# Leaving 448 bytes free behind h: where the operands of a TensorE-bound kernel begin in SBUF

## Chip, cores and metric

The kernel runs on one core of a Trainium2 chip. The metric is the device time of one execution in microseconds. The time before is the median of three runs, 1344.51 us (1344.51 to 1344.74).

## What is computed

Two layers of a streaming encoder trunk over 512 tokens of width 1024, in float32. Layer 0 mixes tokens with a chunked state-space scan (Mamba-2 SSD, inner width 2048, 32 heads, 8 groups), layer 1 with a short gated convolution. Each mixer is followed by a gated feed-forward network with a depthwise convolution (hidden width 2816), and each of the four parts stands between two RMS norms with a residual.

```python
def conv_ffn(h, w_up, conv_w, conv_b, w_down):
    up = h @ w_up
    gate = causal_dwconv(up[..., :FFN_HIDDEN], conv_w, conv_b)
    val = up[..., FFN_HIDDEN:]
    return (jax.nn.silu(gate) * val) @ w_down

def reference(x, ...):
    for i in range(DEPTH):
        h = rms_norm(x, mix_pre_g[i])
        m = ssd_mixer(h, ...) if i % 2 == 0 else shortconv_mixer(h, ...)
        x = x + rms_norm(m, mix_post_g[i])
        f = conv_ffn(rms_norm(x, ffn_pre_g[i]), ...)
        x = x + rms_norm(f, ffn_post_g[i])
    return x
```

## The kernel before

Each engine has its own instruction stream, written out by hand, and semaphores join them. Matrix products run in the type float32r, the fast form of fp32 on TensorE. So that precision is kept, each operand is split into a high part (a copy rounded to float32r) and a low part (what the copy lost), and each product is three matmuls: high by high, high by low, low by high, all added up in one PSUM bank.

**Weights.** A unit is 128x1024 numbers of a weight matrix; there are 228 of them, in a fixed order (`SOURCES`). SyncE loads unit u into one of two halves of `w_raw`, ScalarE writes `w_hi` (L355) and VectorE `w_lo` (L585). `w_hi` and `w_lo` have three slots during the scan and five afterwards.

**Units.** For all products that go into a mixer or an FFN, `unit` (L858) holds a 128x128 piece of the weights stationary in the array and streams h past it: `h_hi` and `h_lo` hold the normed input turned around, 1024 channels by 512 tokens. A unit is 8 pieces by three matmuls of 512 columns (`three`, L849 to L852). The first three units behind each of the three inner boundaries are done in two halves of 256 columns (`half_unit`, L869), by the same lines.

**Projections.** For the products out of a mixer or an FFN, `project` (L891) does it the other way round: 128 tokens of the inner tiles are stationary (`y_hi`, `y_lo` behind the scan; `hid_hi`, `hid_lo` behind FFN and short convolution) and 512 columns of the weights stream past them (L911 to L913).

**Plain fp32.** The scan's own products (L1006, L1021, L1031, L1039) and all transposes (L888, L939, L1009, L1014) are plain fp32 matmuls. They come between units, behind groups and at boundaries.

**Where things lie.** SBUF tiles are given addresses in the order in which the code asks for them (L161 to L225): `x_tok`, `h_hi`, `h_lo`, then `w_raw`, the slots of `w_hi` and `w_lo`, constants and parameters, and behind them the tiles of the scan with y, or in the same place later those of the FFNs with hid. All of these take a multiple of 512 bytes per partition. Before the change all of them begin at a remainder of 128 modulo 512, and slices of whole 128-column pieces (512 bytes) keep that remainder.

Of the kernel before, what the change touches and what calls it, by code (L numbers as in the profile page):

```python
# [10 lines left out]
P = 128  # L11
# [4 lines left out]
def build(nc, x, mix_pre_g, mix_post_g, ffn_pre_g, ffn_post_g, ssd_w_in, ssd_conv_w, ssd_conv_b,  # L16
# [135 lines left out]
    with ctx:  # L152
        def sb(name, shape, dt=F32, stack=ctx):
            return stack.enter_context(nc.sbuf_tensor(name, shape, dt))
# [5 lines left out]

        x_tok = sb("x_tok", [P, C, D])  # L161
        h_hi, h_lo = sb("h_hi", [P, DT, T], F32R), sb("h_lo", [P, DT, T], F32R)
        w_raw = sb("w_raw", [P, 2, D])
        w_hi = [sb(f"w_hi{n}", [P, D], F32R) for n in range(3)]
        w_lo = [sb(f"w_lo{n}", [P, D], F32R) for n in range(3)]
# [972 lines left out]
```

## Time and profile before

| | |
|---|---|
| median of three runs | 1344.51 us |
| the profiled execution | 1345.21 us |
| its span, first to last instruction | 1343.5 us |
| TensorE busy | 1332.1 us, 99% |
| VectorE busy | 783.9 us, 58% |
| ScalarE busy | 568.9 us, 42% |
| granted TensorE clock, mean | 0.999 of full speed |

The profile is one execution, 0.7 us above the median. Busy times of TensorE are made of matmuls that overlap: each lasts longer than the step to the next, and its end is modelled. What a matmul costs in a row of matmuls is therefore read from the starts in the timeline, not from the durations.

### The profile page before, as it was taken

The page shows a single profiled execution, that of the slowest core. Times are in us where ns is not written, and L with a number is a line of the kernel's source. Part 1 is how long each engine was busy: PE and PEld are TensorE (multiplying, and loading weights), DVE is VectorE, ACT ScalarE, POOL GpSimd, SP SyncE. Part 2 cuts the span into 40 slices and gives each one's busy share as a digit, 9 for nine tenths or more (in the row PEclk, how much of TensorE's full clock was granted, in tenths as well). Part 3 has the DMA queues.
Part 4 walks back from the last instruction along what each step waited for, and adds up shares of the span by engine and source line. Part 5 has one row for each costly group of instructions (what it writes and reads, how often), then busy time and mean ns, then how long its engine had stood idle before and what let it go on. Part 6 is the DMA issues. An engine that isn't in the chain of part 4 may idle for free.

```text
span 1343.5 us, 15937 instructions
## 1 busy us (share of the span) xinstructions
PE 1332.1 (99%) x6474; PEld 1116.8 (83%) x6474; DVE 783.9 (58%) x1139; ACT 568.9 (42%) x875; POOL 24.8 (2%) x28
## 2 busy tenths in 40 slices
PE   8999999999999999999999999999999999999998
PEld 7888888888888988888888888888898888888886
DVE  4888888888525566656542265445566666654223
ACT  6666655566316434333331172222554433333112
POOL 0000000000000000000000000000000000000000
PEclk9999999999999999999999999999999999999999
DMA  4533233432331233333343313334223333333331
GB/s 144 168 101 100 86 107 111 125 111 79 108 121 55 79 96 109 99 104 96 95 125 113 101 54 94 94 98 132 70 69 105 110 94 96 102 101 126 96 108 63
DMA packets 181773, 135.70 MB, mean 101 GB/s; under 512 B 5645, under 2 KB 169893, under 8 KB 180677
## 3 DMA queue, kind: packets, MB, share of 16 engines
q1 hardware_dynamic: 181653, 134.62, 33.4%
q8 instruction: 51, 0.84, 0.3%
q14 instruction: 21, 0.17, 0.0%
q10 hardware_dynamic: 48, 0.07, 0.0%
HBM read 132.51 MB, written 2.16 MB: 100 GB/s over the span
## 4 chain that ended last, share of the span: by engine, by line
PE 98%; ACT 1%; DMA 0%; DVE 0%; SPq 0%; issue 0%; DVEq 0%; ACTq 0%
PE bank L850 22%; PE bank L852 22%; PE bank L851 22%; PE bank L913 9%; PE bank L911 9%; PE bank L912 9%; PE bank L1031 1%; PE bank L1039 1%; PE bank L888 1%; PE bank L1021 1%; PE bank L1014 1%; PE bank L1006 1%; DMA pages<-in_ssd_norm_w 0%; PE bank L1009 0%; ACT h_hi L370 0%
## 5 line engine op out<-in xcount | busy, mean ns | idle before, releaser
L850 PE MATMUL bank<-h_hi,w_hi 128*128 128x512 f32 (+1 forms) x1352 | 513.0, 379 | 0.0
L852 PE MATMUL bank<-h_lo,w_hi 128*128 128x512 f32 (+1 forms) x1352 | 510.9, 378 | 0.0
L851 PE MATMUL bank<-h_hi,w_lo 128*128 128x512 f32 (+1 forms) x1352 | 510.8, 378 | 0.0
L585 DVE TENSOR_TENSOR w_lo<-w_raw,w_hi 128x1024 fp32r<-128x1024 f32 x228 | 285.8, 1257 | 321.6 <-ACT w_hi L355 321.6
L355 ACT ACTIVATE w_hi<-w_raw 128x1024 fp32r<-128x1024 f32 x228 | 238.1, 1052 | 195.8 <-PE bank L913 172.1
L852 PEld LDWEIGHTS bank<-h_lo,w_hi 128*128 128x128 f32 x1352 | 254.3, 188 | 47.5
L851 PEld LDWEIGHTS bank<-h_hi,w_lo 128*128 128x128 f32 x1352 | 254.4, 188 | 46.6
L850 PEld LDWEIGHTS bank<-h_hi,w_hi 128*128 128x128 f32 x1352 | 254.4, 188 | 46.4
L911 PE MATMUL bank<-w_hi,hid_hi 128*128 128x512 f32 x416 | 162.4, 390 | 0.0
L913 PE MATMUL bank<-w_hi,hid_lo 128*128 128x512 f32 x416 | 161.9, 389 | 0.0
L912 PE MATMUL bank<-w_lo,hid_hi 128*128 128x512 f32 x416 | 161.8, 389 | 0.0
L913 PEld LDWEIGHTS bank<-w_hi,hid_lo 128*128 128x128 f32 x416 | 78.1, 188 | 16.2
L912 PEld LDWEIGHTS bank<-w_lo,hid_hi 128*128 128x128 f32 x416 | 78.1, 188 | 16.1
L911 PEld LDWEIGHTS bank<-w_hi,hid_hi 128*128 128x128 f32 x416 | 78.1, 188 | 16.0
L781 DVE SCALAR_TENSOR_TENSOR acc<-cpad,par,acc 128x512 f32<-128x512 f32 x104 | 77.9, 749 | 4.4 <-ACT acc L542 1.8
L645 DVE SCALAR_TENSOR_TENSOR feat<-pad,par,feat 128x512 f32<-128x512 f32 x96 | 71.5, 751 | 13.5 <-ACT feat L407 11.3
L546 ACT ACTIVATE acc<-acc 128x512 f32<-128x512 f32 x44 | 27.8, 633 | 115.7 <-DVE acc L781 115.7
L542 ACT ACTIVATE acc<-cpad,par 128x512 f32<-128x512 f32 x44 | 35.9, 815 | 82.1 <-DVE cpad L794 82.1
L549 ACT ACTIVATE hid_hi<-gated 128x512 fp32r<-128x512 f32 x44 | 27.8, 633 | 81.2 <-DVE gated L803 81.2
L786 DVE TENSOR_TENSOR hid_lo<-gated,hid_hi 128x512 fp32r<-128x512 f32 x52 | 36.0, 692 | 36.4 <-ACT hid_hi L549 30.8
L911 PE MATMUL bank<-w_hi,y_hi 128*128 128x512 f32 x128 | 50.3, 393 | 0.0
L913 PE MATMUL bank<-w_hi,y_lo 128*128 128x512 f32 x128 | 49.9, 390 | 0.0
(146 smaller groups left out, 944.1 us busy)
## 6 DMA issues: line engine op xcount, KB each, us to landing
w_raw<-in_ffn_w_up SPq DMA_DIRECT2D x88, 512.0 KB, 3.8
w_raw<-in_ssd_w_in SPq DMA_DIRECT2D x48, 512.0 KB, 3.9
w_raw<-in_ffn_w_down SPq DMA_DIRECT2D x44, 512.0 KB, 3.6
w_raw<-in_sc_w_in SPq DMA_DIRECT2D x24, 512.0 KB, 3.7
acs_b<-acs_dram SPq DMA_DIRECT2D x8, 1024.0 KB, 6.4
w_raw<-in_ssd_w_out SPq DMA_DIRECT2D x16, 512.0 KB, 3.6
w_raw<-in_sc_w_out SPq DMA_DIRECT2D x8, 512.0 KB, 3.6
x_tok<-in_x SPq DMA_DIRECT2D x4, 512.0 KB, 5.3
```

The lines of the kernel that those rows point to most:

```text
L355: nc.scalar.activation(w_hi[slot(u)][:], w_raw[:, u % 2, :], ACT.Copy).then_inc(w_hi_done, 1)
L542: nc.scalar.activation(acc[:], cpad[:, CW - 1:CW - 1 + T], ACT.Identity, bias=one(col_ffn_b(layer, t)), scale=one(col_ffn_w(layer, CW - 1, ...
L585: nc.vector.tensor_tensor(w_lo[slot(u)][:], w_raw[:, u % 2, :], w_hi[slot(u)][:].bitcast(F32), ALU.subtract).then_inc(w_lo_done, 1)
L645: nc.vector.scalar_tensor_tensor(out=feat[:, f, :], in0=pad[:, f % 2, tap:tap + T], scalar=one(col_ssd_w(tap, page_tile)), in1=feat[:, f, ...
L781: nc.vector.scalar_tensor_tensor(out=acc[:], in0=cpad[:, tap:tap + T], scalar=one(cols(tap)), in1=acc[:], op0=ALU.mult, op1=ALU.add).then_ ...
L786: nc.vector.tensor_tensor(hid_lo[:, t, :], gated[:], hid_hi[:, t, :].bitcast(F32), ALU.subtract).then_inc(hid_lo_done, 1)
L850: nc.tensor.matmul(dst, wh, xh, start=start, stop=False)
L851: nc.tensor.matmul(dst, wl, xh, start=False, stop=False)
L852: return nc.tensor.matmul(dst, wh, xl, start=False, stop=stop)
L911: nc.tensor.matmul(dst[:], in_hi[:, k, toks], hi, start=k == 0, stop=False)
L912: nc.tensor.matmul(dst[:], in_hi[:, k, toks], lo, start=False, stop=False)
L913: last = nc.tensor.matmul(dst[:], in_lo[:, k, toks], hi, start=False, stop=k == b.tiles - 1)
```

## The change

One tile more is asked for behind `h_lo`: 112 numbers of 4 bytes per partition that nothing reads or writes. What is allocated after it moves up by 448 bytes.

```diff
         x_tok = sb("x_tok", [P, C, D])
         h_hi, h_lo = sb("h_hi", [P, DT, T], F32R), sb("h_lo", [P, DT, T], F32R)
+
+        sb("gap", [P, 112])
         w_raw = sb("w_raw", [P, 2, D])
         w_hi = [sb(f"w_hi{n}", [P, D], F32R) for n in range(3)]
         w_lo = [sb(f"w_lo{n}", [P, D], F32R) for n in range(3)]
```

`x_tok`, `h_hi` and `h_lo` still begin at 128 modulo 512; weights, y, hid and all other tiles begin at 64.

## Rows read from the trace of the kernel before

**Rows 1.** The page: busy us by engine; TensorE's granted clock in 40 slices, tenths.

```profile
PE 1332.1 (99%) x6474; PEld 1116.8 (83%) x6474; DVE 783.9 (58%) x1139; ACT 568.9 (42%) x875; POOL 24.8 (2%) x28
PEclk9999999999999999999999999999999999999999
```

**Rows 2.** The page: the chain that ended last, share of the span.

```profile
PE 98%; ACT 1%; DMA 0%; DVE 0%; SPq 0%; issue 0%; DVEq 0%; ACTq 0%
PE bank L850 22%; PE bank L852 22%; PE bank L851 22%; PE bank L913 9%; PE bank L911 9%; PE bank L912 9%; PE bank L1031 1%; PE bank L1039 1%; PE bank L888 1%; PE bank L1021 1%; PE bank L1014 1%; PE bank L1006 1%; DMA pages<-in_ssd_norm_w 0%; PE bank L1009 0%; ACT h_hi L370 0%
```

**Rows 3.** Groups by form: line, operation, shapes, count | busy us, mean ns | idle before.

```profile
L850 PE MATMUL bank<-h_hi,w_hi 128*128 128x512 f32 x1208 | 472.0, 391 | 0.0
...
L911 PE MATMUL bank<-w_hi,hid_hi 128*128 128x512 f32 x416 | 162.4, 390 | 0.0
...
L911 PE MATMUL bank<-w_hi,y_hi 128*128 128x512 f32 x128 | 50.3, 393 | 0.0
...
L850 PE MATMUL bank<-h_hi,w_hi 128*128 128x256 f32 x144 | 41.0, 285 | 0.0
```

**Rows 4.** Timeline, first up stage: start us, duration us, engine, instruction.

```profile
499.96 0.39 PE L852 MATMUL bank<-h_lo,w_hi 128*128 128x512 f32 x1
499.96 0.19 PEld L850 LDWEIGHTS bank<-h_hi,w_hi 128*128 128x128 f32 x1
...
501.32 0.39 PE L852 MATMUL bank<-h_lo,w_hi 128*128 128x512 f32 x1
```

**Rows 5.** Timeline of TensorE, down projection; nine matmuls between.

```profile
700.10 0.39 PE L911 MATMUL bank<-w_hi,hid_hi 128*128 128x512 f32 x1
...
702.37 0.39 PE L912 MATMUL bank<-w_lo,hid_hi 128*128 128x512 f32 x1
```

**Rows 6.** Timeline of TensorE, half units; 29 matmuls between.

```profile
441.12 0.28 PE L851 MATMUL bank<-h_hi,w_lo 128*128 128x256 f32 x1
...
444.72 0.28 PE L851 MATMUL bank<-h_hi,w_lo 128*128 128x256 f32 x1
```

**Rows 7.** Timeline of TensorE, plain fp32: neighbours of one kind merged, with their count.

```profile
58.85 1.46 PE L1021 MATMUL bank<-xdd,b_tok 128*128 128x256 f32 x6
...
419.71 1.04 PE L888 MATMUL bank<-ident,x_tok 128*128 128x128 f32 x8
```

**Rows 8.** Groups by form, plain fp32.

```profile
L888 PE MATMUL bank<-ident,x_tok 128*128 128x128 f32 x96 | 12.4, 272 | 0.0
L1021 PE MATMUL bank<-xdd,b_tok 128*128 128x256 f32 x48 | 11.6, 378 | 0.0
...
L1021 PEld LDWEIGHTS bank<-xdd,b_tok 128*128 128x128 f32 x48 | 9.1, 189 | 1.5
```

**Rows 9.** The page: groups of the split, and DMA issues (KB, us to landing).

```profile
L585 DVE TENSOR_TENSOR w_lo<-w_raw,w_hi 128x1024 fp32r<-128x1024 f32 x228 | 285.8, 1257 | 321.6 <-ACT w_hi L355 321.6
L355 ACT ACTIVATE w_hi<-w_raw 128x1024 fp32r<-128x1024 f32 x228 | 238.1, 1052 | 195.8 <-PE bank L913 172.1
...
w_raw<-in_ffn_w_up SPq DMA_DIRECT2D x88, 512.0 KB, 3.8
```

**Rows 10.** Windows, one scan group: length; PE, PEld, DVE, ACT, POOL busy (count); clock; DMA.

```profile
92.00:131.70 39.70, 39.57 (x216) 33.24 (x215) 33.62 (x54) 23.91 (x36) 2.90 (x2) 1.00 0.36 106
```

**Rows 11.** Timeline of TensorE behind transposes of the scan; nine matmuls between first and last.

```profile
53.60 0.39 PE L851 MATMUL bank<-h_hi,w_lo 128*128 128x512 f32 x1
...
54.06 0.40 PE L850 MATMUL bank<-h_hi,w_hi 128*128 128x512 f32 x1
...
54.30 0.39 PE L851 MATMUL bank<-h_hi,w_lo 128*128 128x512 f32 x1
...
55.91 0.39 PE L852 MATMUL bank<-h_lo,w_hi 128*128 128x512 f32 x1
```

**Rows 12.** Windows, 100 us of an up stage and 100 us mostly down projection.

```profile
500.00:600.00 100.00, 100.00 (x443) 82.84 (x442) 61.66 (x76) 38.10 (x49) 0.00 (x0) 1.00 0.34 99
640.00:740.00 100.00, 100.00 (x443) 82.80 (x442) 40.91 (x44) 29.20 (x33) 0.00 (x0) 1.00 0.37 116
```

## The prediction

> **What bounds the kernel now.** I read the page first: TensorE is busy 99% of the span, at the full granted clock in every slice, while VectorE has 58% and ScalarE 42% [rows 1]. The chain of waits agrees: 98% of the span is TensorE, and nearly all of that is six matmul lines [rows 2]. So nothing that VectorE, ScalarE or a DMA does faster or slower by a few per cent moves the end; only the step from one matmul to the next can. The groups give the counts [rows 3]. L850, L851 and L852 have 1208 matmuls each of 512 columns (3 x 1208 = 3624, the units: h streams, a weight slice is stationary) and 144 each of 256 columns (432, the half units). L911 to L913 have 416 + 128 each (3 x 544 = 1632, the projections: weights stream, hid or y is stationary).
>
> The durations in those rows overlap, so I take start-to-start steps from the timeline. In the first up stage six steps take 501.32 - 499.96 = 1.36 us, 0.2267 us each, and the next weight load starts with each matmul [rows 4]. A projection has ten steps in 702.37 - 700.10 = 2.27 us, 0.227 [rows 5]. The half units have 30 steps in 444.72 - 441.12 = 3.60 us, 0.120 [rows 6]. Going from 256 to 512 columns adds 0.1067 us, so 0.1067 is what 256 columns cost to stream and each matmul carries a fixed 0.120 - 0.1067 = 13.3 ns besides, in all three forms. Plain fp32 does not carry it: six matmuls of 256 columns cover 1.46 us, and less the last one's 0.378 that is five steps of 0.216; eight transposes of 128 columns cover 1.04, less 0.272, seven steps of 0.110 [rows 7, 8]. From 128 to 256 columns that is 0.106, so the fixed part is about 4 ns there, and half as many columns pass in a unit of time. Their weight load lasts 0.189 [rows 8], as long as that of the fast form (0.19) [rows 4].
>
> **The change, part by part.** It adds and removes no instruction, wait or transfer. 448 bytes per partition lie unused behind h_lo. Every tile allocated earlier keeps its address (x_tok, h at remainder 128 modulo 512); every one behind it moves up by 448, from 128 to 576 = 512 + 64. All tile sizes ahead of and among them are multiples of 512, so the remainder is one number per side. Four kinds of access change.
>
> First, the transfers into w_raw and the rest, now at 64. They land 3.8 us after issue [rows 9], while a unit lasts 24 x 0.2267 = 5.4 us and two buffers take turns. Cost nothing; the cover would be gone only at a landing of some 7 us.
>
> Second, VectorE and ScalarE. The split of one unit takes 1.05 + 1.26 us [rows 9], and even a group of the scan, the densest stage for VectorE, has 33.6 busy of 39.7 us [rows 10]. Operands slower by a few per cent cost nothing, then; the cover would be gone where VectorE has 39 us of work in a group. Nor does this cap a gain below: 144 matmuls of a group faster by 10.7 ns take 1.5 us from 39.7, and 38.2 is above 33.6.
>
> Third, the units and half units: h streams from 128 as before, the weights are now loaded from 64. Before, both streams began at the same remainder; after, the load begins 64 bytes behind. What is this worth? No row has two remainders, so it is bounded by other rows. The gain ends at the fixed part of plain fp32, that is 0.216 for 512 columns and 0.110 for 256: 3624 x (226.7 - 216) ns = 38.8 us and 432 x (120 - 110) = 4.3 us, together 43.1. The loss is bounded by rows in which the same matmuls are slower with nothing else changed. After a restart the units do not fall into their pace at once: from 53.60 to 55.91 there are ten steps of 0.231 on average, one of them 0.24 [rows 11], and then the steady 0.2267. Operands, remainders and the clock are those of the quiet stretch. At 0.231, 4.3 x (3624 + 432) = 17.4 us are lost; at the single worst step, 13.3 x 4056 = 54.
>
> I take the gain end. [...] The fast form takes two columns in the time in which plain fp32 takes one, and pays; plain fp32, with an equally long weight load, does not. [...]
>
> [...]
>
> Fourth, the projections: weights and y or hid both move from 128 to 64, so they keep their standing to each other. I cost them at nothing; if what counts is where the stationary operand itself begins, they gain too, 1632 x 10.7 ns = 17.5 us.
>
> The sum: 43.1 us from the units and half units. The profiled run took 1345.2 with a span of 1343.5, 0.7 above the median of 1344.5; the difference is the same in both, so 1344.5 - 43.1 = 1301.4 us. Late next is still TensorE: it would have 1289 of 1300.
>
> **The rivals.** (a) Both kinds of matmul gain, because the remainder of the stationary operand alone decides: 1344.5 - 43.1 - 17.5 = 1283.9. For it: units and projections have the same 0.2267 now and the same remainder 128 for stationary operands. Against it: in the projections the two streams keep their standing.
>
> (b) Nothing happens: the 13.3 ns belong to the fast form itself, as its equal size in three forms suggests, and the uneven steps are a start-up matter of TensorE. Or the allocator places the tiles otherwise than the code says. Time 1344.5, with 0.2% about what a measurement of this kernel can tell from no change, so 1341.8 to 1347.2. [...]
>
> (c) Slower: the new phase is a worse one. The two streams then settle at a step like those after a restart, 0.231 in place of 0.2267, in units and half units: 1344.5 + 17.4 = 1361.9. It decides as soon as the settled step is above 0.2274 (2.7 us over 4056 matmuls is 0.7 ns). For it: ten steps in a row at 0.231 with the same operands show that worse phases exist. Against it: these steps do not last; within some 3 us every unit comes to the same 0.2267.
>
> **How the numbers follow.** Units alone gain: 0.37. Also the projections: 0.15. No change: 0.28. Slower: 0.20. The forecast is the first, 1301.4; a part of that gain (a settled step between 0.216 and 0.226) lies between it and no change and belongs to it. Faster by over 0.2% is then 0.37 + 0.15 = 0.52, the same 0.28, slower 0.20. The range leaves out the slower case, 2 in 10, and goes from (a) with some 2 us for the rounding of 0.216, 1282, to the upper edge of no change, 1347. Cases of one sign, faster, hold just over half; the forecast's own range is 1290 to 1341.
>
> **What would show it.** Steps in the same stretches: 0.216 in a unit of an up stage and 0.110 to 0.112 in half units, 0.227 still in a projection, shows the forecast; 0.216 in both shows (a); 0.2267 everywhere (b); a settled step of 0.228 or more in units (c). VectorE and ScalarE durations should keep within 1%, the landing of w_raw near 3.8 us. [...] What would make the prediction wrong is a fixed part that answers neither to the weight load nor to addresses.

## The result

The changed kernel takes 1351.53 us (median of six runs, 1351.31 to 1351.85), the kernel before 1344.74 us beside it: a ratio of 1.0051, 95% interval 1.0041 to 1.0061. It is slower by 6.8 us where the prediction had it 43 us faster. Lines of the changed kernel carry numbers higher by two: L852 to L854 are the three matmuls of a unit, L913 to L915 those of a projection.

The page of after: busy us by engine, granted clock, shares of the chain that ended last.

```profile
PE 1339.0 (99%) x6474; PEld 1116.4 (83%) x6474; DVE 784.3 (58%) x1139; ACT 569.1 (42%) x875; POOL 24.8 (2%) x28
...
PEclk9999999999999999999999999999999999999999
...
PE 98%; DMA 0%; DVE 0%; ACT 0%; SPq 0%; issue 0%; DVEq 0%; ACTq 0%
```

Counts and clock are those of before, and so is the chain but for 1% of ScalarE [rows 1, 2]: the same 6474 matmuls, no new wait. The span is 1350.0 us instead of 1343.5, so I look for the difference in the step from one matmul to the next. The timeline of after, first up stage; 29 matmuls stand between the last two rows.

```profile
500.09 0.39 PE L852 MATMUL bank<-h_hi,w_hi 128*128 128x512 f32 x1
500.32 0.39 PE L853 MATMUL bank<-h_hi,w_lo 128*128 128x512 f32 x1
500.55 0.39 PE L854 MATMUL bank<-h_lo,w_hi 128*128 128x512 f32 x1
...
507.42 0.39 PE L854 MATMUL bank<-h_lo,w_hi 128*128 128x512 f32 x1
```

Thirty steps in 507.42 - 500.55 = 6.87 us are 0.2290 each; before they were 0.2267 [rows 4]. At the full resolution of the trace (1 ns) the settled steps are 226, 229 and 231 or 232 in turn. The half units of after, 26 matmuls between:

```profile
441.76 0.28 PE L853 MATMUL bank<-h_hi,w_lo 128*128 128x256 f32 x1
...
444.94 0.28 PE L853 MATMUL bank<-h_hi,w_lo 128*128 128x256 f32 x1
```

Twenty-seven steps in 3.18 us, 0.1178 each, against 0.120 [rows 6]: these became faster. And a down projection of after, eleven matmuls between:

```profile
700.21 0.39 PE L915 MATMUL bank<-w_hi,hid_lo 128*128 128x512 f32 x1
...
702.93 0.39 PE L915 MATMUL bank<-w_hi,hid_lo 128*128 128x512 f32 x1
```

Twelve steps in 2.72 us, 0.2267, unchanged [rows 5]. Over the whole trace, a unit's matmul went from 226.86 to 228.95 ns on average and a half unit's from 120.45 to 118.41: 3624 x 2.09 = +7.6 us and 432 x 2.04 = -0.9 us, together +6.7 us of the measured 6.8. (The unit means leave out 26 steps of over 300 ns each, which are restarts behind other matmuls; with them both means are some 0.8 ns higher and the difference is the same. The half unit means keep the three restarts of some 200 ns; without them they are 119.88 and 117.80.)

### The profile page after: what moved, and what is told of

Read it like the earlier page. It is cut to its first block, busy times and chain, and to the rows that moved or that the text cites. A ratio compares the mean times of both kernels' runs of the same rounds, so it can differ in the third digit from the quotient of the medians.

```text
span 1350.0 us, 15937 instructions
## 1 busy us (share of the span) xinstructions
PE 1339.0 (99%) x6474; PEld 1116.4 (83%) x6474; DVE 784.3 (58%) x1139; ACT 569.1 (42%) x875; POOL 24.8 (2%) x28
## 3 DMA queue, kind: packets, MB, share of 16 engines
HBM read 132.51 MB, written 2.16 MB: 100 GB/s over the span
## 4 chain that ended last, share of the span: by engine, by line
PE 98%; DMA 0%; DVE 0%; ACT 0%; SPq 0%; issue 0%; DVEq 0%; ACTq 0%
PE bank L852 22%; PE bank L854 22%; PE bank L853 22%; PE bank L915 9%; PE bank L913 9%; PE bank L914 9%; PE bank L1033 1%; PE bank L1041 1%; PE bank L890 1%; PE bank L1023 1%; PE bank L1016 1%; PE bank L1008 1%; DMA pages<-in_ssd_norm_w 0%; PE bank L1011 0%; ACT h_hi L372 0%
## 5 line engine op out<-in xcount | busy, mean ns | idle before, releaser
L852 PE MATMUL bank<-h_hi,w_hi 128*128 128x512 f32 (+1 forms) x1352 | 517.6, 383 | 0.0
L854 PE MATMUL bank<-h_lo,w_hi 128*128 128x512 f32 (+1 forms) x1352 | 512.9, 379 | 0.0
L587 DVE TENSOR_TENSOR w_lo<-w_raw,w_hi 128x1024 fp32r<-128x1024 f32 x228 | 285.9, 1257 | 319.8 <-ACT w_hi L357 319.7
L357 ACT ACTIVATE w_hi<-w_raw 128x1024 fp32r<-128x1024 f32 x228 | 238.2, 1052 | 196.6 <-PE bank L915 173.2
L854 PEld LDWEIGHTS bank<-h_lo,w_hi 128*128 128x128 f32 x1352 | 253.8, 188 | 52.4
L852 PEld LDWEIGHTS bank<-h_hi,w_hi 128*128 128x128 f32 x1352 | 254.1, 188 | 46.3
L913 PE MATMUL bank<-w_hi,hid_hi 128*128 128x512 f32 x416 | 162.4, 390 | 0.0
L915 PE MATMUL bank<-w_hi,hid_lo 128*128 128x512 f32 x416 | 162.0, 389 | 0.0
L915 PEld LDWEIGHTS bank<-w_hi,hid_lo 128*128 128x128 f32 x416 | 78.1, 188 | 16.2
L913 PEld LDWEIGHTS bank<-w_hi,hid_hi 128*128 128x128 f32 x416 | 78.1, 188 | 16.1
L913 PE MATMUL bank<-w_hi,y_hi 128*128 128x512 f32 x128 | 50.3, 393 | 0.0
L915 PE MATMUL bank<-w_hi,y_lo 128*128 128x512 f32 x128 | 49.9, 390 | 0.0
```

The source lines that it names most:

```text
L357: nc.scalar.activation(w_hi[slot(u)][:], w_raw[:, u % 2, :], ACT.Copy).then_inc(w_hi_done, 1)
L587: nc.vector.tensor_tensor(w_lo[slot(u)][:], w_raw[:, u % 2, :], w_hi[slot(u)][:].bitcast(F32), ALU.subtract).then_inc(w_lo_done, 1)
L852: nc.tensor.matmul(dst, wh, xh, start=start, stop=False)
L854: return nc.tensor.matmul(dst, wh, xl, start=False, stop=stop)
L913: nc.tensor.matmul(dst[:], in_hi[:, k, toks], hi, start=k == 0, stop=False)
L915: last = nc.tensor.matmul(dst[:], in_lo[:, k, toks], hi, start=False, stop=k == b.tiles - 1)
```

## The experiments

**Theories.** By the distance theory (theory 1 in the expectations) the pace depends on how far the start of the weights lies from the start of the data streamed past them. A weight load of 0.19 us starts with the matmul before its own [rows 4]. Its rivals: the weights' own address decides (theory 2: remainder 64 worse than 128), or the pace is fixed by the instruction and addresses have no part in it. The expectations name the theories that they set against each other. Distances are given modulo 256 below, the start of the stationary tile minus the start of the streamed one, so in a unit weights minus h; the change itself has 64 - 128, that is 192. No trace prints addresses: the distances follow from the order and the sizes in which the code asks for its tiles. Unless another diff is shown, a run has one line behind `h_lo`, with N a quarter of the gap in bytes:

```diff
+        sb("gap", [P, N])
         w_raw = sb("w_raw", [P, 2, D])
```

### Moving everything, and moving the weights alone

In e1 the gap of the change stands ahead of x_tok, so that h moves with the weights and all begin at 64.

```diff
+        sb("gap", [P, 112])
         x_tok = sb("x_tok", [P, C, D])
```

> The 448 bytes lie ahead of x_tok instead of behind h, so h, weights, y and hid all begin at 64 modulo 512. Theory 1 (standing: only the distance from the start of the streaming operand to the start of the weight load counts, modulo 512): distance 0 again, settled step in units 0.2267 us, half units 0.120, time 1344.7 us. Theory 2 (own address: an operand that begins at 64 is itself slow to load or to stream in a unit): step 0.229 as after the change, time 1351.5 or more.

> A gap of 64 bytes behind h: h at 128, weights, y and hid at 192, so the weight load begins 64 bytes ahead of the streaming operand instead of 64 behind it. Theory 1 in its symmetric form (only the size of the distance counts): units at 0.229 and 1351.5 us, as after the change. Theory 1 with a sign (a load that is ahead is met at another moment than one that is behind): a step other than 0.2267 and 0.229, between 0.216 and 0.231, so 1306 to 1362 us. Theory 2: 64 is avoided, so 1344.7 us. Projections at 0.227 in all.

> A gap of 128 bytes: weights, y and hid at 256, h at 128, distance 128. Theory 1: a third settled step, between 0.216 and 0.231 us, 1306 to 1362 us; if two reads meet only where they begin within 64 bytes of each other, the units lose their fixed part and take 0.216, 1306 us. Theory 2: 1344.7 us.

> A gap of 256 bytes: weights, y and hid at 384, h at 128, distance 256, the largest that there is modulo 512. Theory 1: another settled step; if the distance at the start is what keeps the two reads apart, this is the best one, 0.216 us and 1306 us. Theory 2: 1344.7 us.

e1 took 1344.93 us (ratio 1.0001, 0.999 to 1.0013), e2 1366.9 (1.0166, 1.0136 to 1.0195), e3 1363.75 (1.0142, 1.0113 to 1.0172), e4 1344.67 (0.9999, 0.9988 to 1.001). First the timeline of e1 in an up stage, then that of e2; eight and eleven matmuls between.

```profile
499.78 0.39 PE L853 MATMUL bank<-h_lo,w_hi 128*128 128x512 f32 x1
...
501.82 0.39 PE L853 MATMUL bank<-h_lo,w_hi 128*128 128x512 f32 x1
```

```profile
499.68 0.39 PE L853 MATMUL bank<-h_lo,w_hi 128*128 128x512 f32 x1
...
502.48 0.39 PE L853 MATMUL bank<-h_lo,w_hi 128*128 128x512 f32 x1
```

With everything at 64 the step is 2.04 / 9 = 0.2267 us; with h at 128 and the weights 64 bytes further it is 2.80 / 12 = 0.2333. So the address theory falls (weights at 64 in e1 cost nothing), and so does a fixed pace (64 bytes of nothing cost 22 us in e2). The distance counts, and 256 bytes of it count as none, which points to a period of 256 and not the 512 in which the change is worded; e5 below tests that. None of the steps that theory 1 expected came: e2 and e3 (0.2324) lie above its 0.216 to 0.231, and e4, where it wanted another step, took the 1344.7 us of theory 2, which e2 refutes. That distance 0 is alike wherever the two tiles lie, the projections bear out too: in every run with a gap behind h both of their tiles moved together, and their step stayed between 226.8 and 227.0 ns. The other distances were measured with the streamed tile at 128 only, but for a part of e9.

### The shape of it

> A gap of 192 bytes: distance from h to the weights 192. Theory 1a (the distance counts modulo 256, as the equal pace at 0 and 256 suggests): 448 and 192 are the same distance, so the units take 229.0 ns in the same pattern of three as after the change, and the time is 1351.5 us. Theory 1b (0 and 256 are alike by chance, the period is 512): some other step, not 229.0.

> A gap of 32 bytes: distance 32. Theory 1c (the loss grows from 0 to 64 bytes): a step between 226.7 and 233.3, some 230 ns, 1344.7 + 3.3 x 3624 ns = 1357 us. Theory 1d (only the count of whole 64-byte pieces matters): 226.7 ns and 1344.7 us, or 233.3 and 1367, and nothing between.

> A gap of 224 bytes, by theory 1a the same as 32 bytes behind. Between the 229.0 ns of 192 and the 226.7 of 256: some 228 ns, 1348 us, by theory 1c; 226.7 or 229.0 by theory 1d. Any step below 226.7 would mean that distance 0 is not the best one.

> A gap of 16 bytes behind h. If the pace follows the distance smoothly, units lie between 226.7 (0) and 233.3 (32), near 230, that is about 1356 us. If it is only distance 0 that is exempt, units have 233.3 as at 32, 1367 us. If places within the same 64 bytes count alike, 226.7 would be expected for 16 too, but 32 has spoken against that: 1344.7 us.

> A gap of 240 bytes behind h (16 short of the period of 256). Smooth: between 233.3 (224) and 226.7 (256), near 230, 1356 us. Only distance 0 exempt: 233.3 as at 224, 1367 us.

> A gap of 160 bytes behind h, between 128 (units 232.4 ns per step) and 192 (229.0). If the pace follows the distance in steps between measured neighbours: 229.0 to 232.4, so 1351.5 to 1363.8 us. [...]

> A gap of 96 bytes behind h, between 64 (233.3) and 128 (232.4). By the neighbours: 232.4 to 233.3, 1363.8 to 1367 us. [...]

Steps are means over the profiled execution, in ns, with restarts left out and kept as in the result above; the time is the median.

| distance | run | 512 columns | 256 columns | us |
|---|---|---|---|---|
| 0 | before, e1, e4 | 226.9 | 120.4 | 1344.7 to 1344.9 |
| 16 | e15 | 233.3 | 118.9 | 1367.0 |
| 32 | e6 | 233.3 | 118.9 | 1367.2 |
| 64 | e2 | 233.3 | 117.0 | 1366.9 |
| 96 | e18 | 234.3 | 119.3 | 1371.4 |
| 128 | e3 | 232.4 | 119.6 | 1363.8 |
| 160 | e17 | 233.3 | 120.6 | 1368.0 |
| 192 | after, e5 | 228.9 | 118.4 | 1351.5 |
| 224 | e7 | 233.3 | 118.1 | 1366.8 |
| 240 | e16 | 226.9 | 120.4 | 1344.5 |

e5 is the change's distance made with 192 bytes instead of 448, and has its steps and its time: the period of 256 holds. e7 was expected between its neighbours and lies far above both, e17 above both of its own, and e18 above both: nothing here is smooth. Whether the good place is a single address was the question of e15 and e16: 16 bytes below it nothing changes (ratio 1.0000, 0.9989 to 1.0011), which neither expectation of e16 had; 16 above it all is lost. The timeline of e15, then of e16, eleven matmuls between:

```profile
499.61 0.40 PE L851 MATMUL bank<-h_hi,w_hi 128*128 128x512 f32 x1
...
502.41 0.40 PE L851 MATMUL bank<-h_hi,w_hi 128*128 128x512 f32 x1
```

```profile
499.70 0.39 PE L852 MATMUL bank<-h_hi,w_lo 128*128 128x512 f32 x1
...
502.42 0.39 PE L852 MATMUL bank<-h_hi,w_lo 128*128 128x512 f32 x1
```

Twelve steps take 2.80 us in e15, 0.2333 each, and 2.72 us in e16, 0.2267 each. No distance tried takes the mean step of the units below 226.8 ns; 0 and 240 are the best, and the kernel before stood there. The half units do not follow them, and are fastest at 64; but 432 x 3.5 ns is 1.5 us against the 22 us that the units lose there.

What the settled steps have in common is a size. At distance 0 a matmul of 512 columns takes 106.7 ns more than one of 256, which is 106.7 / 16 = 6.67 ns for a piece of sixteen columns; 512 columns are 32 such pieces, 213.3 ns. Then 226.67 is 34 pieces and 233.33 is 35; the three steps of the change are 226 + 229 + 232 = 687 ns, 103 pieces; the seven after which e18 repeats are 1640 ns, 246 pieces. Over such a cycle the sum comes out in whole pieces of 16 columns, 64 bytes of a partition. What happens within a step no trace shows.

### Tiles that only weight loads read: the projections

In a projection hid and y are read by weight loads alone. e8 leaves the units alone and moves y and hid by 64 bytes against the weights that stream: one gap among the scan's tiles ahead of y, one ahead of the FFN's tiles with hid.

```diff
+            sb("gap_y", [P, 16], stack=ssd)
...
+            sb("gap_hid", [P, 16], stack=rest)
```

> No gap behind h; instead 64 bytes are left free between the weights and the tiles of the scan with y, and the same between the weights and the inner tiles of the FFNs. Now the units keep distance 0 and the projections get a stationary operand that begins 64 bytes ahead of the streaming one. If the pace comes from the two operands of a matmul: projections at 233.3 ns as the units had with a gap of 64, units at 226.7, time 1344.7 + 1632 x 6.6 ns = 1355.5 us. If it is a matter of h alone (where h lies, or who else uses it): nothing changes, 1344.7.

It took 1355.05 us (1.0074, 1.0044 to 1.0103). Windows of 100 us of e8, an up stage and a stretch mostly of down projection (length; PE, PEld, DVE, ACT, POOL busy with counts; clock; DMA), and its timeline in the projection, eleven matmuls between:

```profile
500.00:600.00 100.00, 100.00 (x443) 82.83 (x442) 61.51 (x77) 37.56 (x47) 0.00 (x0) 1.00 0.34 100
640.00:740.00 100.00, 100.00 (x435) 81.41 (x434) 40.50 (x44) 30.47 (x35) 0.00 (x0) 1.00 0.35 111
```

```profile
703.70 0.40 PE L915 MATMUL bank<-w_hi,hid_lo 128*128 128x512 f32 x1
...
706.50 0.40 PE L915 MATMUL bank<-w_hi,hid_lo 128*128 128x512 f32 x1
```

The up stage holds its 443 matmuls, the projection loses eight of them [rows 12], with a step of 2.80 / 12 = 0.2333. At 6.6 ns each, 1632 matmuls lose 10.8 us; 10.1 were measured. The same holds with the roles of weights and activations exchanged, so it is no property of a tile. The moved tiles are read by weight loads alone: in e8 the load of L913 that starts at 703.71 us, beside the matmul at 703.70, lasts 0.19 us, as loads did before [rows 4]. Whether the load makes the step longer, this does not show.

### Which load? A run that did not tell

e9 moves only w_lo by 64 bytes, in all five slots (the two made later likewise; what lies behind moves by a multiple of 256), to see behind which of three matmuls the longer step comes. The diff is shown in part.

```diff
+        sb("gap_lo", [P, 16])
         w_lo = [sb(f"w_lo{n}", [P, D], F32R) for n in range(3)]
+        sb("gap_back", [P, 48])
```

> Only the low weights stand 64 bytes on (w_lo at 192 modulo 256, w_hi and everything else at 128, in all five slots). In a unit the three matmuls run high, low, high weights. If a matmul is held up by the load that runs beside it, which is that of the next matmul, the step from the first (h_hi, w_hi) to the second is the long one, some 233 ns, and the other two keep 227; if by the load of its own weights, the step behind h_hi, w_lo is the long one. Either way a third of the loss of the gap of 64: 1344.7 + 1208 x 6.6 ns = 1352.7 us. If neither, and the pace is set by how the unit starts, no such third.

It took 1367.24 us (1.0167), far above the 1352.7 expected: w_lo also streams in the projections, now past a hid that begins 64 bytes below it, which the expectation had overlooked (their step rose to 232.0). In the units the mean is 231.1, with 229.2, 235.6 and 228.5 behind the three matmuls. The longest is behind h_hi, w_lo, where the second reading wanted it. But all three changed although one distance did, so a step doesn't belong to one pair of operands. Whether a load has a part in a step, and which load, this leaves open.

### Half of a load

The middle matmul loads and uses 64 stationary columns instead of 128 and writes 64 rows of the result instead of 128, once without a gap (e13) and once with 64 bytes (e14).

```diff
-                nc.tensor.matmul(dst, wl, xh, start=False, stop=False)
+                nc.tensor.matmul(dst[0:64], wl[:, 0:64], xh, start=False, stop=False)
```

> Addresses as before; in a unit only the middle one of three matmuls (the one with w_lo) loads and uses 64 stationary columns in place of 128, so its load moves half the data; the output is not the reference's. Theory A (the 13.3 ns that are left at distance 0 also come from meeting the weight load): the step in which the short load runs falls by half of 13.3 or more, to 220 or below, the two others stay at 226.7; 1208 steps x 6.7 ns = 8.1 us, so 1336.5 us. Theory B (the 13.3 ns belong to the float32r form and no load has a part in them): all steps 226.7, 1344.7 us.

> The same short middle load, with a gap of 64 bytes behind h, where all three steps were 233.3 with full loads. Theory A (each step is drawn out by the load that runs in it): the one step with the short load falls to 226.7 or below and the other two stay at 233.3, mean at most 231.1, 1208 x 6.7 = 8.1 us less than 1366.9, so 1358.8 us. Theory B (the step depends only on where the two operands begin, not on how much the load reads): 233.3 in all three, 1366.9 us.

e13 took 1353.62 us (1.0067, 1.0044 to 1.009), e14 1366.35 (1.0162, 1.0132 to 1.0191). Timeline of TensorE in e13, its weight loads (PEld) too; two and four matmuls stand in the gaps.

```profile
499.76 0.39 PE L850 MATMUL bank<-h_hi,w_hi 128*128 128x512 f32 x1
...
500.45 0.39 PE L850 MATMUL bank<-h_hi,w_hi 128*128 128x512 f32 x1
500.45 0.13 PEld L851 LDWEIGHTS bank<-h_hi,w_lo 128*64 128x64 f32 x1
500.68 0.40 PE L851 MATMUL bank<-h_hi,w_lo 128*64 128x512 f32 x1
500.68 0.19 PEld L852 LDWEIGHTS bank<-h_lo,w_hi 128*128 128x128 f32 x1
...
501.83 0.39 PE L850 MATMUL bank<-h_hi,w_hi 128*128 128x512 f32 x1
```

The load of 64 columns is shorter, 0.13 instead of 0.19 us, and nine steps take 501.83 - 499.76 = 2.07 us: 0.230 instead of 0.2267. Both theories of e13 miss: the units became slower, not faster, though less was read. The edit narrows the matmul along with its load, so e13 doesn't show which of the two did it. In e14 they keep 0.2333, as its theory B said. So a smaller load lowered the step in neither run; why it rose at distance 0, no run shows.

### The order of the stream

Does the order in which h is streamed count too? "Without banks" stands in the expectations for theory 1, by which only the two starts count. e10 to e12 stream h in pieces of 16 columns, half and half in turn, and write the results to the same columns as before: backwards with a gap of 64 (e10), backwards without a gap (e11), forwards without one (e12).

```diff
+def by_bank(ap):
+    (row, parts), (one, n) = ap.ap
+    h = n // 2
+    return bass.AP(ap.tensor, ap.offset + (h - 16 if SIGN < 0 else 0), [[row, parts], [16 * SIGN, h // 16], [h, 2], [1, 16]])
...
             def three(dst, wh, wl, xh, xl, start, stop):
+                dst, xh, xl = by_bank(dst), by_bank(xh), by_bank(xl)
```

> Gap of 64 as in e2; besides, units and half units stream h not from first to last column but in pieces of 16 columns (64 bytes) in the order 15, 31, 14, 30, 13, 29 and so on, written to the matching PSUM columns, so that two successive pieces lie in one 64-byte place modulo 256 and the places are passed backwards. [...] Theory 1 without banks (only where the two start counts): 233.3 as in e2, 1367 us. If broken access itself costs time: more than 1367.

> The order of e10 without a gap. [...] Without banks: 226.7 as well, since the start is as before. With a cost of the broken access: longer than that, and the same surplus as in e10.

> Pairs of pieces as in e10, but passed forwards (0, 16, 1, 17, 2, 18 and so on), no gap. [...]

e10 and e11 miss. e11 took 1366.62 us (1.0162), its units 232.9 ns per step instead of 226.7, and e12 1391.8 (1.0349). e10 stays below the 1367 us of its expectation, and has two times and nothing between: four runs from 1343.4 to 1344.1 and four from 1352.6 to 1353.3, so its median of 1348.34 says nothing; in the profiled one, of the lower kind, the units have 226.8. What the units do in the other kind no trace shows. Timeline of e12, eight matmuls between:

```profile
499.93 0.40 PE L859 MATMUL bank<-h_hi,w_hi 128*128 128x512 f32 x1
...
502.09 0.40 PE L859 MATMUL bank<-h_hi,w_hi 128*128 128x512 f32 x1
```

2.16 / 9 = 0.2400 us, 36 pieces, the slowest settled step of all runs. The places of the tiles in e11 and e12 are those of before; only the order of the addresses differs, and the step goes from 226.7 to 232.9 and 240.0. At distance 64 the backward order brought 233.3 down to 226.8 in the profiled execution. The results in PSUM are written in the changed order too, and no run separates this from the order of reading. But a price of the broken order alone would be the same in e10 and e11, which differ only in the gap: 226.8 and 232.9 ns. So order and distance count together; how, no run shows.

## Why the prediction was wrong

**The bound: right.** TensorE's step is what sets the end; the 6.8 us are accounted for by it to 0.1 us.

**Transfers, VectorE, ScalarE at nothing: right.** Groups and landing of after, then the window that holds one scan group before:

```profile
L587 DVE TENSOR_TENSOR w_lo<-w_raw,w_hi 128x1024 fp32r<-128x1024 f32 x228 | 285.9, 1257 | 319.8 <-ACT w_hi L357 319.7
L357 ACT ACTIVATE w_hi<-w_raw 128x1024 fp32r<-128x1024 f32 x228 | 238.2, 1052 | 196.6 <-PE bank L915 173.2
...
w_raw<-in_ffn_w_up SPq DMA_DIRECT2D x88, 512.0 KB, 3.8
```

```profile
92.00:131.70 39.70, 39.58 (x213) 33.00 (x213) 33.63 (x54) 23.67 (x35) 2.90 (x2) 1.00 0.36 105
```

1257 and 1052 ns per instruction and 3.8 us to landing are those of before [rows 9], and VectorE's 33.63 us in this window too [rows 10]. Only TensorE lost: a whole group, from the start of its product of xdd and b_tok (L1021 before, L1023 after) to that of the next, takes 39.97 us instead of 39.71, and its 144 matmuls of units at 2.09 ns more make 0.30. The window, whose length is fixed, ends that much short of a group and holds 213 matmuls instead of 216.

**Projections at nothing: right, and for the reason given.** Both of their operands moved together. That this reason holds is e8: when they are moved apart, 6.6 ns per matmul are lost.

**A step that answers to addresses: right in kind.** e1 (units at 226.8 ns with both tiles moved), e2 (233.3 with the weights alone moved) and e8 (projections at 233.3) show it: 64 unused bytes took the same matmuls from 226.7 to 233.3 ns. So the step is not set by the instruction alone. Whether the 13.3 ns at distance 0 are, as rival (b) had it, and whether the weight load has a part, no run shows.

**The failing step: "I take the gain end".** It took the 13.3 ns for the cost of equal remainders, and the move by 64 bytes for the way out of it. That equal remainders cost anything was the author's estimate; no run shows it. The runs show the reverse: none of the ten distances measured beats equal remainders for 512 columns, and the mean step of the units came below 226.8 ns at no distance, order or size of load. Two things led there. The gain end came from another instruction, plain fp32 [rows 7, 8], the loss end from the same one behind a restart [rows 11]; for a change that adds and removes no instruction the nearer row was the second, and it held no settled step better than the present one. And the 13.3 ns were read as a cost of equal remainders, where the rows only said that all three kinds of matmul carry it at equal remainders. Nor are they a fixed part that a new distance takes from both widths alike: after the change the two widths are 0.2290 - 0.1178 = 0.1112 us apart instead of 0.1067, the wider one slower than before and the narrower one faster.

**The next weight load starts with each matmul: right.** At 499.96 the load of L850 begins with the matmul of L852 and lasts 0.19 us [rows 4]. Before and after the page counts as many loads as matmuls, 6474. No run settled whether the pace depends on a load.

**Rival (c): the direction came true, the size did not.** The settled step of the units is above its point of decision, 0.2290 against 0.2274. But its term was 4.3 ns for every matmul of units and half units, 17.4 us. Measured are 2.1 ns for 3624 of them and -2.0 ns for 432, 6.7 us. The steps after a restart did not give the price of this distance; other distances cost 5.5 to 7.4 ns, this one 2.1. That half units would go the other way no row of before could show.

**The steps after a restart.** Timeline of after behind the same transposes, nine matmuls between:

```profile
53.51 0.40 PE L853 MATMUL bank<-h_hi,w_lo 128*128 128x512 f32 x1
...
55.81 0.39 PE L854 MATMUL bank<-h_lo,w_hi 128*128 128x512 f32 x1
```

Ten steps in 2.30 us, 0.230: practically the 0.231 of before [rows 11]. They didn't fall; the settled pace of 0.229 rose towards them.

**What stays open.** Whether the 13.3 ns at distance 0 could be avoided at all, and whether a load has any part in them or in what other distances add. No run shows a way below 34 pieces for the units. Why the pace depends on the distance as the table has it, and why 192 is cheap where 160 and 224 are not, no run shows either.

## What to carry to other kernels

Where a row of equal float32r matmuls is the bound, the place of its stationary tile against its streamed tile was worth up to 2% in this kernel; measure a few distances within 256 bytes rather than reason one out, and keep equal remainders unless one measures better. An empty tile that shifts everything behind it is no neutral edit: 16 bytes cost 22 us here (e15). And when only addresses change, bound the change by rows of the same instruction, not by another instruction that happens to be faster.

## What the runs showed of the hardware that was not expected

- The pace of these back-to-back float32r matmuls was the same at distances 256 bytes apart, for both pairs tried (0 and 256: 1344.7 us, 226.8 to 226.9 ns; 192 and 448: 1351.5 us, 228.9 ns), and the good place is one-sided: 240 and 0 give 226.9 ns, 16 gives 233.3 (e16, before, e15).
- Where all units have one distance and full loads, settled steps come out as whole numbers of 16-column pieces over cycles of one to seven matmuls: 34 (before), 34.33 (after), 34.86 (e3), 35 (e2), 35.14 (e18) and 36 (e12) on average. In e13 the cycle has fifteen matmuls and 34.47 pieces on average.
- A narrower matmul with a smaller weight load slowed the row in e13: with one load in three of 0.13 instead of 0.19 us the step was 229.8 instead of 226.9 ns at distance 0.
- The kernel of e10 had two times in its eight executions with nothing between: 1343.4 to 1344.1 or 1352.6 to 1353.3 us, at a granted clock of 0.999 to 1.0 in both.
